# Scores of the prompt tiles: plain float32 queries and keys against split ones in three passes, heads alternating

## What was changed

Keys and queries of a pair of heads are evacuated to one buffer each. ScalarE then copies the 32 sample tokens to a small float32 buffer and the 512 prompt tokens to a float32r buffer (high part); VectorE subtracts it for the low part. High and low parts have two buffers each, by the parity of the stage. The scores of a prompt tile are three matmuls for each head, issued head 0, head 1, head 0, and so on. A pair of heads now waits as one for its two banks. The scores of the sample tokens stay plain float32.

```diff
                     if j == 0:
                         pe.wait_ge(kv_evac, evs)
+                        pe.wait_ge(qk_lo_done, 2 * qk_stage(st))
...
                     if j >= 2 and t != 0:
-                        pe.wait_ge(s_added, st.at("s") + j - 1)
-                    lhs = qT[hs, par, q0:q0 + r]
...
+                        pe.wait_ge(s_added, st.at("s") + j)
                     if t < QT:
-                        m = nc.tensor.matmul(score_bank(j, t), lhs, kT[hs, par, 0:keys(t)],
-                                             start=True, stop=True)
+                        for n, (q, k) in enumerate(((q_hi, k_hi), (q_lo, k_hi), (q_hi, k_lo))):
+                            for hh, hs in enumerate(heads):
+                                m = nc.tensor.matmul(score_bank(j + hh, t), q[par][hs, t * P:(t + 1) * P],
+                                                     k[par][hs, 0:keys(t)], start=n == 0, stop=n == 2)
+                                if n == 2:
+                                    m.then_inc(s_ps, 1)
+                        return
...
-                        for i in range(SCORE_STEPS[s]):
+                        for i in range(0, SCORE_STEPS[s], 2):
                             scores(s + i)
...
+                def split_qk(k):
+                    src, hi = (kT, k_hi) if k == 0 else (qT, q_hi)
+                    act.wait_ge(kv_evac, st.ev() + k + 1)
+                    if st.st > 1:
+                        act.wait_ge(s_ps, st.at("s"))
+                    nc.scalar.activation(qk_dec[:, k // 2, st.new, :], src[:, SEQ:TOK], ACT.Copy)
+                    nc.scalar.activation(hi[st.new][:], src[:, 0:SEQ], ACT.Copy).then_inc(qk_hi_done, 1)
...
+                    if st.new is not None and s == evac_steps(st)[0]:
+                        split_qk(0)
+                    if st.new is not None and s == evac_steps(st)[2]:
+                        split_qk(2)
...
+            def low_qk(st, k):
+                src, hi, lo = (kT, k_hi, k_lo) if k == 0 else (qT, q_hi, q_lo)
+                dve.wait_ge(qk_hi_done, 2 * qk_stage(st) + 1 + k // 2)
+                nc.vector.tensor_tensor(lo[st.new][:], src[:, 0:SEQ], hi[st.new][:].bitcast(F32), ALU.subtract)\
+                    .then_inc(qk_lo_done, 1)
...
                 for s in range(STEPS + 2):
+                    if st.new is not None and s in (6, 14):
+                        low_qk(st, 0 if s == 6 else 2)
```

More of the change, by code:

```diff
@@ L297, in program @@
         sums = sb("sums", [P, 2, 3, HALF])
+        xy_at = cursor[0]
         xy = sb("xy", [P, TOK])
@@ L392, in program @@
         o_lo = sb("o_lo", [P, KT, TOK], F32R)
-        qT = sb("qT", [P, 2, TOK])
-        kT = sb("kT", [P, 2, TOK])
+        qT = sb("qT", [P, TOK])
+        kT = sb("kT", [P, TOK])
+        split_q = size([1, SEQ])
+        q_hi = [sb_at("q_hi0", [P, SEQ], F32R, cursor[0]), sb_at("q_hi1", [P, SEQ], F32R, sums_at + 2 * split_q)]
+        q_lo = [sb_at("q_lo0", [P, SEQ], F32R, cursor[0] + split_q), sb_at("q_lo1", [P, SEQ], F32R, work_at + size([1, 2, P]))]
+        k_hi = [sb_at("k_hi0", [P, SEQ], F32R, sums_at), sb_at("k_hi1", [P, SEQ], F32R, xy_at)]
+        k_lo = [sb_at("k_lo0", [P, SEQ], F32R, sums_at + split_q), sb_at("k_lo1", [P, SEQ], F32R, acc_at)]
+        qk_dec = sb_at("qk_dec", [P, 2, 2, DEC], F32, work_at + size([1, 2, P]) + split_q)
+        cursor[0] += 2 * split_q
+        assert size([1, 2, P]) + split_q + size([1, 2, 2, DEC]) <= size([1, 2, TOK]) and 3 * split_q <= size([1, 2, 3, HALF])
         vT = sb("vT", [P, TOK])
@@ L529, in program @@
         kv_evac = sem("kv_evac")
+        qk_hi_done = sem("qk_hi_done")
+        qk_lo_done = sem("qk_lo_done")
         tr_ps = sem("tr_ps")
@@ L656, in split_next, with qk_stage @@
                     half_split(u, s % 4)
+        def qk_stage(st):
+            return st.st + (8 if st.kind == "c" else 0)
         def ahead(st):
@@ L1388, in turn @@
                         pe.wait_ge(kv_evac, evs + 1)
-                        src = kT[:, new, :]
+                        src = kT[:, :]
                     elif i == 1:
@@ L1401, in turn @@
                         pe.wait_ge(cache_k[new], 16 * (st.same_new + 1))
-                        nc.tensor.transpose(ps_t[0:DEC, 0:P], kT[:, new, SEQ:TOK], ident[:])
+                        nc.tensor.transpose(ps_t[0:DEC, 0:P], kT[:, SEQ:TOK], ident[:])
                         nc.tensor.transpose(ps_t[0:DEC, P:2 * P], vT[:, SEQ:TOK], ident[:])
@@ L1411, in scores @@
                 def scores(j):
[L1412 to L1415, removed]
+                    t, par = order[j][0], st.par
+                    heads = (slice(0, HD), slice(HD, P))
                     if j == 0:
@@ L1423, in scores @@
                     if j >= 2 and t != 0:
-                        pe.wait_ge(s_added, st.at("s") + j - 1)
-                    lhs = qT[hs, par, q0:q0 + r]
-                    if t == QT:
-                        settle(pe)
+                        pe.wait_ge(s_added, st.at("s") + j)
                     if t < QT:
-                        m = nc.tensor.matmul(score_bank(j, t), lhs, kT[hs, par, 0:keys(t)],
-                                             start=True, stop=True)
-                    else:
-                        out = score_bank(j, t)
+                        for n, (q, k) in enumerate(((q_hi, k_hi), (q_lo, k_hi), (q_hi, k_lo))):
[5 more added lines that the diff above has]
+                        return
+                    settle(pe)
+                    for hh, hs in enumerate(heads):
+                        out, lhs = score_bank(j + hh, t), qk_dec[hs, 1, par, :]
                         nc.tensor.matmul(out[:, 0:PAST], lhs, ckT[hs, par, :], start=True, stop=True)
-                        m = nc.tensor.matmul(out[:, PAST:PAST + DEC], lhs, kT[hs, par, SEQ:TOK],
-                                             start=True, stop=True)
-                    m.then_inc(s_ps, 1)
+                        nc.tensor.matmul(out[:, PAST:PAST + DEC], lhs, qk_dec[hs, 0, par, :],
+                                         start=True, stop=True).then_inc(s_ps, 1)
                 def transpose_probs(j, q):
@@ L1906, in _, with first_stage @@
             rows_of(3)
-            def first_stage(st, evac, empty_turn):
+            def first_stage(st, evac, empty_turn, split_qk):
                 j = st.j
@@ L1938, in evac @@
                     act.wait_ge(unit_done, ws.count[("q", st.j, st.st, k), halves[-1]])
-                    dst = (kT[:, st.new, :], vT[:], qT[:, st.new, :])[k]
+                    if k != 1 and a != 1 and qk_stage(st) > 0:
+                        act.wait_ge(qk_lo_done, 2 * qk_stage(st) - 1 + k // 2)
+                    dst = (kT[:, :], vT[:], qT[:, :])[k]
                     src = pair((0, 1, 0)[k]) if a is None else bank((0, 2, 3)[k])
@@ L2001, in stage @@
                 if st.st == 0:
-                    first_stage(st, evac, empty_turn)
+                    first_stage(st, evac, empty_turn, split_qk)
                     return
@@ L2545, in first_stage @@
                 split(("q", j, 1, int(st.kind == "c")))
+                low_qk(st, 0)
+                low_qk(st, 2)
+            def low_qk(st, k):
[3 more added lines that the diff above has]
+                    .then_inc(qk_lo_done, 1)
             def stage(st):
```

## What the kernel has to compute

```python
D_MODEL, SEQ, DEC_SEQ, PAST_LEN, HEAD_DIM = 1024, 512, 32, 256, 64

def _forget_core(q, k, v, dq, dk, q_pos, k_pos):             # mixer C, 16 heads
    s = jnp.einsum('bqhd,bkhd->bhqk', q, k).astype(jnp.float32) * ATTN_SCALE
    s = s + jnp.swapaxes(dq, 1, 2)[..., :, None] - jnp.swapaxes(dk, 1, 2)[..., None, :]
    s = jnp.where(k_pos[None, :] <= q_pos[:, None], s, NEG_INF)
    p = jax.nn.softmax(s, axis=-1).astype(v.dtype)
    return jnp.einsum('bhqk,bkhd->bqhd', p, v)

# mixer A: 8 heads, s = q k * ATTN_SCALE + bias of the relative position
# mixer B: 4 heads of two halves, s = q_i k_i * ATTN_SCALE - slope * distance, softmax(1) - lam * softmax(2)
q, k, v, fl = jnp.split(h @ w_in, [D_C, 2 * D_C, 3 * D_C], axis=-1)
```

## Where the time went without the edit

| what | value |
|---|---|
| time, median of 3 | 2371.69 us (2368.49 to 2374.72) |
| profiled execution, its own time | 2374.16 us |
| its span in the profile | 2372.1 us |
| mean granted TensorE clock | 0.995 of full speed |
| busy: PE, PEld, DVE, ACT, POOL | 97%, 93%, 62%, 38%, 13% |
| chain that ended last: PE, DVE, ACT | 86%, 8%, 2% |
| of that, score matmuls L1429 | 2% |
| stretch 495 to 900 us (mixer A/B), busy PE, DVE, ACT | 388.39, 266.36, 210.02 us of 405 |
| stretch 1495 to 1900 us (mixer C), busy PE, DVE, ACT | 384.66, 262.51, 199.63 us of 405 |

### One profiled run, no edit

The page is one execution under the profiler, slowest core; times in us unless marked ns, Lnnn a source line. Parts: engine busy times, 40 slices in busy tenths (PEclk is TensorE's granted clock), DMA queues, the critical chain, the costliest instruction groups (busy, mean ns, idle before and its releaser), DMA issues.

```text
span 2372.1 us, 45187 instructions
## 1 busy us (share of the span) xinstructions
PE 2300.0 (97%) x18688; PEld 2196.3 (93%) x18688; DVE 1473.2 (62%) x2692; ACT 910.8 (38%) x1972; POOL 303.2 (13%) x362
## 2 busy tenths in 40 slices
PE   7999999989998999999999999998899999999999
PEld 4999999978887999999999999998788789999999
DVE  4588858665667756667576676757666675543323
ACT  4322233455566422223442222334555563222223
POOL 0000002321103400001220000124011161000000
PEclk9999999999999999999999999999999999999999
DMA  7456546422223145445514454552233322433322
GB/s 246 124 171 174 173 128 167 123 69 80 75 74 102 37 125 151 143 131 160 154 54 134 142 152 123 171 136 62 77 110 102 91 81 58 139 107 90 92 82 71
DMA packets 392795, 277.64 MB, mean 117 GB/s; under 512 B 11136, under 2 KB 349856, under 8 KB 392592
## 3 DMA queue, kind: packets, MB, share of 16 engines
q1 hardware_dynamic: 385792, 254.77, 37.2%
q0 software_dynamic: 6800, 19.99, 2.9%
HBM read 263.48 MB, written 12.81 MB: 116 GB/s over the span
## 4 chain that ended last, share of the span: by engine, by line
PE 86%; DVE 8%; ACT 2%; issue 2%; DMA 2%; SPq 0%; POOL 0%; DVEq 0%; ACTq 0%; POOLq 0%
PE lin L1076 63%; PE lin L1375 10%; PE lin L1096 2%; PE ps_s L1429 2%; PE ps_o L1510 2%; DVE acc L2120 1%; DMA raw<-in_ffn_w_down 1%; PE ps_t L1451 1%; DVE w_lo L2081 1%; PE ps_t L1398 1%; DVE h_lo L2237 1%; PE ps_s L1151 1%; DVE neg_max L2590 1%; ACT w_hi L1619 1%; DVE sums L2172 1%
## 5 line engine op out<-in xcount | busy, mean ns | idle before, releaser
L1076 PE MATMUL lin<-h_hi,w_hi 128*128 128x272 f32 x2640 | 566.6, 289 | 3.3 <-ACT work L1699 2.1
L1076 PE MATMUL lin<-h_hi,w_lo 128*128 128x272 f32 x2640 | 564.0, 289 | 0.0
L1076 PE MATMUL lin<-h_lo,w_hi 128*128 128x272 f32 x2640 | 561.8, 288 | 0.0
L2081 DVE TENSOR_TENSOR w_lo<-raw,w_hi 128x1024 fp32r<-128x1024 f32 (+1 forms) x264 | 319.9, 1215 | 286.5 <-ACT w_hi L1619 285.6
L1076 PEld LDWEIGHTS lin<-h_hi,w_hi 128*128 128x128 f32 x2640 | 421.7, 188 | 5.2 <-ACT work L1699 2.8
L1076 PEld LDWEIGHTS lin<-h_lo,w_hi 128*128 128x128 f32 x2640 | 422.0, 189 | 0.0
L1076 PEld LDWEIGHTS lin<-h_hi,w_lo 128*128 128x128 f32 x2640 | 419.3, 189 | 0.0
L1619 ACT ACTIVATE w_hi<-raw 128x1024 fp32r<-128x1024 f32 (+1 forms) x264 | 271.2, 1036 | 186.0 <-DMA raw<-in_ffn_w_down 149.0
L2120 DVE SCALAR_TENSOR_TENSOR acc<-raw,silu_c,acc 128x512 f32<-128x512 f32 x448 | 314.3, 760 | 0.0
L1076 PE MATMUL lin<-act_hi,w_hi 128*128 128x272 f32 x1296 | 283.8, 289 | 4.6 <-DVE w_lo L2081 4.6
L1076 PE MATMUL lin<-act_hi,w_lo 128*128 128x272 f32 x1296 | 281.1, 288 | 0.0
(11 more groups left out here) (357 smaller groups left out, 3443.1 us busy)
## 6 DMA issues: line engine op xcount, KB each, us to landing
raw<-in_w_ada SPq DMA_DIRECT2D x128, 512.0 KB, 4.1
raw<-in_ffn_w_gate SPq DMA_DIRECT2D x88, 512.0 KB, 3.9
raw<-in_ffn_w_up SPq DMA_DIRECT2D x88, 512.0 KB, 3.9
raw<-in_ffn_w_down SPq DMA_DIRECT2D x64, 448.0 KB, 4.2
raw<-in_ffn_w_down SPq DMA_DIRECT2D x32, 512.0 KB, 4.8
raw<-in_w_in_ab SPq DMA_DIRECT2D x24, 512.0 KB, 3.9
raw<-in_w_in_c SPq DMA_DIRECT2D x24, 512.0 KB, 3.8
start_w<-in_w_ada SPq DMA_DIRECT2D x16, 512.0 KB, 11.8
```

What stands on the lines that cost most here:

```text
L1076: m = nc.tensor.matmul(out[a], w_tile(w, k), mv[:, k0 + k, half(a)], start=first and k == 0 and n == 0, stop=last and k == u["tiles"] - 1 ...
L2081: nc.vector.tensor_tensor(w_all(w_l, u["tiles"]), raw_all(u, w_l), w_all(w_h, u["tiles"]).bitcast(F32), ALU.subtract).then_inc(lo_done, 1)
```

## Expected

The prediction took TensorE to set the pace, busy 388 of 405 us in both mixers. From 2371.7 us, an 18 us gain in the prompt scores less 5 us for added waits gave 2358 us, range 2348 to 2371.

## Timing with the edit

The kernel now needs 0.52% more time.

| what | before | after |
|---|---|---|
| time, median | 2372.83 us (4 runs) | 2384.62 us (4 runs, 2382.5 to 2385.89) |
| ratio, 95% interval | | 1.0052, 1.004 to 1.0065 |
| profiled execution, its own time | 2374.16 us | 2382.5 us |
| its span in the profile | 2372.1 us | 2380.6 us |

The change made the kernel 11.8 us slower, where 2358 us had been forecast. The profiled executions differ by less, 8.5 us: that of after is the fastest of its four runs, that of before lies above its median. What follows accounts for the 8.5 us of the two traces first.

The account below looks back on a forecast made before the run.

Parts of the forecast that it names:

- 1.1 us a stage, 16 stages, 18 us: Prompt scores on TensorE: three passes take 2.1 us a stage instead of about 3.2, saving 18 us over 16 stages.
- Running the two heads side by side: Prompt scores: if the heads, on separate rows, overlap, three passes over 1280 columns take 1.8 us, plus 0.3 us for filling.
- now and then delays a probability tile: Per stage, ScalarE gets about 1.5 us and VectorE 1.3 us more, occasionally delaying a probability tile that TensorE waits for.
- near 2 us with handovers: Stage's end: queries' evacuation 0.57, copy 0.55, subtraction 0.6 us, mostly fitting the 3.7 us before the first scores.
- ScalarE comes late to the queries: Rival: split's end delays first scores 1.5 us in each of 16 stages; 2396 us, or 2378 with overlap; slower: chance 0.11.
- I take off 5 us: Allowance against the 18 us gain for delayed probability tiles, heads waiting as one, exposed first splits and the queries' way.

Follow-up runs that it names:

- the last two experiments: Changed kernel with the keys' split late, plus the queries' split early: 2378.28 us; or plus the queries' low part left out: 2370.63 us.
- the first four: Kernel before with three unsplit passes: 2368.49 us; changed kernel with plain float32 scores: 2388.21, keys' split late: 2376.52, passes head by head: 2383.36 us.

## Review

### Why the prediction was wrong: the passes saved a quarter of the forecast, the splits cost far more

**Main cause.** The change is slower by 11.8 us (ratio 1.0052, 1.004 to 1.0065) because making the high and low parts of queries and keys puts new waits ahead of TensorE. With the splits made and the scores left as plain float32 the kernel took 2388.2 us beside 2370.1 us before, 18 us more. Moving the keys' split to later steps of the stage (ScalarE's copy from step 4 to 10, VectorE's subtraction from 6 to 12) brought 2376.5 us, and leaving out the queries' low part besides brought 2370.6 us, the time before (ratios 1.0031 and 0.9998 to the kernel before on the same chip). So some 5 us is where the keys' split stood, and some 6 to 8 us is the low part of the queries, its work and the wait for it: the first scores of 11 of the 16 stages follow its end by 0.10 us. The splits that are left then still cost about what the passes save.

**The gain of "1.1 us a stage, 16 stages, 18 us" from the passes: mis-sized.** This was the sum's main term. For the form before I read the score pieces of 1.06, 0.90 and 0.85 us, 2.8 us, and added 0.4 us that belongs to the hand-over to the next projection in either form. For the new form I counted 2.1 us, and its pieces take 0.89 + 0.77 + 0.84 = 2.5 us when nothing is split. So of the 1.1 us, 0.4 was never in the scores, another 0.4 was too little for the new form, and 0.3 is left. Running the two heads side by side was no gain either, as they did so before: their instructions started 6 ns apart, 589.207 and 589.213 us. What three passes save over two float32 instructions is 0.17 us on 512 keys, 0.13 us on 384, and nothing on 256 and 128, where twelve weight loads replace eight and the pair of tiles takes 0.92 us in both forms. That is 0.30 us a stage and 4.8 us in all by the trace. With the passes alone, and nothing split, the kernel took 2368.5 us beside 2370.1 (ratio 0.9995, 0.9985 to 1.0004). The order of the heads played no part: three passes of one head and then three of the other took 2383.4 us (1.0054), as the change did (1.0052). The Trainium skill's page "TensorE: Matmul & The Clock Gate", section "The mechanism", says that matmuls on different row groups overlap, which the trace shows, and that matmuls start strictly in program order. Here the trace differs: with the program head by head, the first passes of both heads start within 10 ns, ahead of head 0's second; the measurement decides. The same page's section "Back-to-back issue gap" gives about 81 ns for a sustained pair of weight load and matmul of 128 columns; the three 128-key passes here start 61 and 109 ns apart, 85 ns in the mean. That is near the figure, though each of these passes is a pair of 64-row matmuls with two loads.

**That the added work "now and then delays a probability tile": wrong, it delays the same projection step each time.** Over a third of ScalarE's and VectorE's time was free on average. But where the keys were split, both engines stood in the chain that makes the low part of the queries' weights, which was ready 0.28 us before TensorE used it. The keys' two copies on ScalarE (0.83 us) and their subtraction on VectorE (0.69 us) used that up, and the first projection step of the queries started 1.0 us late in six stages of mixer C. TensorE's wait for the weights' low part has no line in the view of waits from 1700 to 1900 us before, 4.5 us after, and none again with the split moved.

**That the queries' way to their low part is "near 2 us with handovers", and fits into the 3.7 us between the last projection step and the first scores: failed.** Evacuation, copy and subtraction take 0.60 + 0.62 + 0.69 = 1.9 us by themselves, near the sum. But the evacuation starts 0.5 us behind the projection's end (1755.06 and 1754.56), and from its start to the subtraction's end at 1758.42 it is 3.4 us, because ScalarE does four other copies and that of the sample tokens in between, and VectorE the low part of the attention's output. That is 3.9 us in all. This way ended 0.10 us before the first scores in 11 of 16 stages: 0.3 us lost in eight of them, 1.9 us in the last stage of mixer A/B, 1.1 us in that of mixer C, and 0.9 us at mixer A/B's first, 6.0 us in all over the trace. The rival "ScalarE comes late to the queries" named the right way with a size of 1.5 us a stage, five times that of the eight. Taking the queries ahead of ScalarE's other work removed the waits of 0.3 us and brought no time: 2378.3 us (ratio 1.0024) beside 1.0031 without it. ScalarE then came 0.7 us later to the last probabilities in three stages, which gave back 2.2 of 3.4 us.

**"I take off 5 us" for all of that** stood for 12 us in the trace (6.0 + 6.0) and 18 us in the time with the splits alone. The sum the trace supports is -4.8 + 6.0 + 6.0 + 1.7 = +8.9 us, against 8.5 us between the profiled spans, an agreement that is in part chance, as the two traces also differ by 0.8 us ahead of the first mixer.

**What stays open.** The medians differ by 11.8 us, 3.3 us more than the spans. The 1.7 us of the sum are more time at half clock, which is not the same in each run; no run isolated it. It also bears on the 18 us with the splits alone, where the trace has 41.0 us at half clock beside 23.9 us before: more than the 12 us of waits can lie in it.

### What to carry to other kernels

Fewer passes save only what the instructions' starts show: look at single starts before assuming that two row halves don't already overlap, and expect little from short tiles: here those of 256 and 128 keys gave nothing, with twelve weight loads in place of eight. An engine that is a third idle can still be late at one step: price added work at the step where it is put, by the margin between the last needed result and its use (here 0.28 us), and for a chain across engines count all that stands in their queues, not the operations' own durations. If a split must be made, put it where its engine has nothing behind it that TensorE waits for.

### What the runs showed of the hardware

A new wait can be followed by TensorE at half clock. In the changed kernel the first scores of the last stage of mixer A/B waited 1.9 us, and shortly after, the granted clock is 0.50 of full (1.2 of 2.4 GHz):

```profile
710.00:712.10 2.10, 0.17 (x6) 0.09 (x4) 0.98 (x3) 1.07 (x5) 1.35 (x3) 1.00 0.46 140
713.50:716.90 3.40, 3.40 (x17) 3.01 (x15) 3.09 (x7) 2.32 (x6) 0.00 (x0) 0.50 0.25 69
```

(stretch, length; busy us of PE, PEld, DVE, ACT and POOL; granted clock; DMA share; GB/s.) In the same places before, TensorE was busy 1.66 us of 2.10, and the clock stayed whole:

```profile
709.50:711.60 2.10, 1.66 (x22) 1.19 (x22) 0.21 (x2) 1.52 (x7) 0.00 (x0) 1.00 0.54 157
713.50:716.90 3.40, 3.01 (x20) 2.17 (x20) 3.33 (x8) 2.16 (x6) 1.21 (x2) 1.00 0.56 158
```

All six traces with the splits made have such a stretch at this place, of 3.4 to 6.8 us (also the one where the wait was down to 1.1 us), and those of before and of the passes alone have none. Half clock is not tied to a new wait, though: before has such a stretch from 555.0 to 558.4 us, where the changed kernel has the full clock. Over all runs the mean granted clock was 0.9962 before (16 runs), 0.9951 with the passes alone (10), 0.9943 after the change (4) and 0.9933 with the keys' split late (7). Of 2370 us, 0.0019 would be 4.5 us between before and after, an estimate from these means that no run tested by itself. It is a loose one: the kernel before had 0.9954 on the chip of the last two experiments (19 runs, against 0.9962 in 16 runs on that of the first four), which is 0.0008 lower with nothing changed.
